# Up-projection weights by chunks of columns, three banks for the last outputs, background work behind the output projection

## What was changed

The weights w_up_conv and w_up_gate are laid out by pieces of 128 columns, in memory and on the chip. Groups 0 and 4 are loaded by four pairs of DMAs, each with a semaphore of its own, on which the step of its columns waits; the other groups are still loaded by one pair. The last four output projections go through three banks in turn instead of two, and VectorE multiplies them by the gate ahead of its step's convolution instead of behind it. In the first stage the square and the scale of the first tile of the next stage move from steps 15 and 17 to 8 and 10, those of the second from 18 and 20 to 15 and 17; GpSimd's part of the first goes ahead of the loads of group 4. The first part of w_down is issued behind the four accumulations of tiles 12 to 15 instead of ahead of them. In the mixer's slots TensorE does the background work behind the output projection, and VectorE does its part behind the last step of the recurrence.

```diff
-        at(w_in + i * 16384, "wc%d" % i, [128, 8, 512], BF16)
+        at(w_in + i * 16384, "wc%d" % i, [128, 4, 8, 128], BF16)
 ...
-SQ_AT = [(15, 18), (5, 11), (5, 11)]
-SCALE_AT = [(17, 20), (7, 13), (7, 13)]
+LAST_BANKS = ["0", "1", "7"]
+SQ_AT = [(8, 15), (5, 11), (5, 11)]
+SCALE_AT = [(10, 17), (7, 13), (7, 13)]
 
 def out_banks(T):
-    return ("3", "2") if T < 11 else ("0", "1")
+    if T < 11:
+        return ("3", "2")
+    n = 2 * (T - 11)
+    return LAST_BANKS[n % 3], LAST_BANKS[(n + 1) % 3]
 ...
 # pe_slot
-    pe_bg(e, B, S, F, tau)
     if tau >= 5:
         pe_O(e, B, S, F, tau - 5)
+    pe_bg(e, B, S, F, tau)
 ...
+def wait_up(e, S, m):
+    k, c = divmod(m, 4)
+    if k in (0, 4):
+        e.wait_ge(S["d_u%d%d" % (k, c)], 32)
+    else:
+        e.wait_ge(S["d_u%d" % k], 32)
 ...
 # pe_ffn
-                e.wait_ge(S["d_u%d" % (m // 4)], 32)
+                wait_up(e, S, m)
 ...
-                i = e.matmul(B["ps" + bu][:, :], wc[:, kc, cols(c)], B["hT0"][:, kc, :], start=kc == 0, stop=kc == 7)
+                i = e.matmul(B["ps" + bu][:, :], wc[:, c, kc, :], B["hT0"][:, kc, :], start=kc == 0, stop=kc == 7)
 ...
 # pe_tail, m == 0
+        e.wait_ge(S["free7"], F.up("7", "kv", NT - 1))
 ...
 # dve_slot
-    dve_bg(e, B, S, F, tau, c)
     if tau >= 1:
         dve_fin(e, B, S, F, tau - 1, c)
+    dve_bg(e, B, S, F, tau, c)
 ...
 # dve_ffn
         for m in range(NFF + 1):
+            if s == 0 and 3 <= m <= 6:
+                dve_x1_last(e, B, S, F, 9 + m)
             if m < NFF:
 ...
-            if s == 0 and 3 <= m <= 6:
-                dve_x1_last(e, B, S, F, 9 + m)
 ...
 # pool_slot, the last
-        pool_load_up(e, G, B, S, 0)
+        pool_load_up_chunks(e, G, B, S, 0)
 ...
 # pool_tail, ahead of the accumulations of tiles 12 to 15
-    e.wait_ge(S["cat"], NT)
-    e.wait_ge(S["hc"], NT)
-    e.dma_start(out=B["wdn_hi"][:, 0:7, :], in_=wdn_rows(G, 8, 15)).then_inc(S["d_dn0"], 16)
 ...
+def pool_load_up_chunks(e, G, B, S, k):
+    for c in range(4):
+        for kind, name in (("c", "w_upc"), ("g", "w_upg")):
+            e.dma_start(out=B["w%s%d" % (kind, k)][:, c].rearrange("p k n -> p (k n)"), in_=G[name][4 * k + c]
+                        ).then_inc(S["d_u%d%d" % (k, c)], 16)
 ...
 def pool_ffn(e, G, B, S, F, c):
+    e.wait_ge(S["cat"], NT)
+    e.wait_ge(S["hc"], NT)
+    e.dma_start(out=B["wdn_hi"][:, 0:7, :], in_=wdn_rows(G, 8, 15)).then_inc(S["d_dn0"], 16)
+    pool_rr(e, B, S, F, NT + 4, c)
+    pool_shift(e, B, S, F, NT + 4)
     e.wait_ge(S["d_x1r"], 64)
     e.wait_ge(S["full7"], F.up("7", "srT"))
-    pool_load_up(e, G, B, S, 4)
+    pool_load_up_chunks(e, G, B, S, 4)
     pool_load_up(e, G, B, S, 5)
 ...
-            pool_rr(e, B, S, F, X, c)
-            pool_shift(e, B, S, F, X)
+            if s >= 1:
+                pool_rr(e, B, S, F, X, c)
+                pool_shift(e, B, S, F, X)
```

More of the change, by code:

```diff
@@ L106 @@
        "s_rs3", "s_yo"]
-    + ["d_u%d" % k for k in range(6)] + ["d_dn0", "d_dn1", "d_gfin", "d_scf", "d_cfs", "d_rp", "d_ya0", "d_ya1", "d_yp0", "d_yp1"]
+    + ["d_u%d" % k for k in range(6)] + ["d_u0%d" % c for c in range(4)] + ["d_u4%d" % c for c in range(4)] + ["d_dn0", "d_dn1", "d_gfin", "d_scf", "d_cfs", "d_rp", "d_ya0", "d_ya1", "d_yp0", "d_yp1"]
     + ["u_init", "u_gelu", "u_bnd", "ysq", "yrs", "yo"]
@@ L213, in allocate @@
     for i in range(3):
-        at(w_in + i * 16384, "wc%d" % i, [128, 8, 512], BF16)
-        at(w_in + i * 16384 + 8192, "wg%d" % i, [128, 8, 512], BF16)
+        at(w_in + i * 16384, "wc%d" % i, [128, 4, 8, 128], BF16)
+        at(w_in + i * 16384 + 8192, "wg%d" % i, [128, 4, 8, 128], BF16)
     w_out = w_in + 6 * 8192
@@ L234, in allocate @@
         at(ht + i * 8192, "hT%d" % i, [128, 8, 512], BF16)
-    at(ht + 8192, "wc3", [128, 8, 512], BF16)
+    at(ht + 8192, "wc3", [128, 4, 8, 128], BF16)
     m1 = ht + 16384
@@ L238, in allocate @@
     at(m1 + 4096, "tab", [128, 2, 8, 64])
-    at(m1, "wg3", [128, 8, 512], BF16)
+    at(m1, "wg3", [128, 4, 8, 128], BF16)
     rot = m1 + 8192
@@ L276, in allocate @@
         at(st + 4096 * i, "xr%d" % i, [128, D])
-    at(st, "wc4", [128, 8, 512], BF16)
-    at(st + 8192, "wg4", [128, 8, 512], BF16)
+    at(st, "wc4", [128, 4, 8, 128], BF16)
+    at(st + 8192, "wg4", [128, 4, 8, 128], BF16)
     w0 = st + 16384
@@ L287, in allocate @@
         at(w0 + 4096 * i, "xr%d" % (i + 2), [128, D])
-    at(w0, "wc5", [128, 8, 256], BF16)
-    at(w0 + 4096, "wg5", [128, 8, 256], BF16)
+    at(w0, "wc5", [128, 2, 8, 128], BF16)
+    at(w0 + 4096, "wg5", [128, 2, 8, 128], BF16)
     m2 = w0 + 8192
@@ L780, in pe_ffn @@
             for kc in range(8):
-                i = e.matmul(B["ps" + bg][:, :], wg[:, kc, cols(c)], B["hT0"][:, kc, :], start=kc == 0, stop=kc == 7)
+                i = e.matmul(B["ps" + bg][:, :], wg[:, c, kc, :], B["hT0"][:, kc, :], start=kc == 0, stop=kc == 7)
             i.then_inc(S["full" + bg], 1)
@@ L850, in pe_ffn_bg @@
                 for kc in range(8):
-                    i = e.matmul(B["ps" + bank][:, n * NS:(n + 1) * NS], w[:, kc, cols(n % 4)], B["s_hT"][:, kc, :],
+                    i = e.matmul(B["ps" + bank][:, n * NS:(n + 1) * NS], w[:, n % 4, kc, :], B["s_hT"][:, kc, :],
                                  start=kc == 0, stop=kc == 7)
@@ L1769, in pool_load_up @@
         src = G[name][o // 128:(o + w) // 128].rearrange("q p n -> p q n")
-        e.dma_start(out=pieces(B["w%s%d" % (kind, k)]), in_=src).then_inc(S["d_u%d" % k], 16)
+        e.dma_start(out=B["w%s%d" % (kind, k)][:].rearrange("p c k n -> p c (k n)"), in_=src).then_inc(S["d_u%d" % k], 16)
+def pool_load_up_chunks(e, G, B, S, k):
[3 more added lines that the diff above has]
+                        ).then_inc(S["d_u%d%d" % (k, c)], 16)
 def wdn_rows(G, a, b):
@@ L1911, in _pieces, with _col_pieces @@
     return np.ascontiguousarray(np.concatenate(parts, axis=0))
+def _col_pieces(w):
+    c = w.reshape(8, 128, w.shape[1] // 128, 128)
+    return np.ascontiguousarray(c.transpose(2, 1, 0, 3)).reshape(-1, 128, 1024)
 def kernel(x_prompt, x_sample, c_prompt, c_sample, state_ret, state_lru_h, state_lru_conv, state_ffn_conv,
@@ L1927 @@
         "w_ada": _pieces(f(w_ada)[0]), "w_in": _pieces(f(w_in)[0]), "w_out": f(w_out)[0],
-        "w_upc": _pieces(f(w_up_conv)[0]), "w_upg": _pieces(f(w_up_gate)[0]), "w_dn": f(w_down)[0],
+        "w_upc": _col_pieces(f(w_up_conv)[0]), "w_upg": _col_pieces(f(w_up_gate)[0]), "w_dn": f(w_down)[0],
         "wr_bd": _blockdiag(f(w_r)[0]), "wi_bd": _blockdiag(f(w_i)[0]), "vfm": np.ascontiguousarray(vfm),
```

## The computation

```python
h = rmsnorm(x, g_mix) * (1 + scale_m) + shift_m
q, k, v, g_ret, x_lru, g_lru = split(h @ w_in)
ret_out = silu(g_ret) * groupnorm(retention(rotary(q), rotary(k), v))   # 4 heads of 128
lru_out = rg_lru(causal_dwconv(x_lru)) * gelu(g_lru)
x = x + gate_m * (concat(ret_out, lru_out) @ w_out)

h = rmsnorm(x, g_ffn) * (1 + scale_f) + shift_f
u, gv = h @ w_up_conv, h @ w_up_gate
f = (gelu(causal_dwconv(u)) * gv) @ w_down
y = rmsnorm(x + gate_f * f, g_final)
```

## The kernel as it stood

| | before |
|---|---|
| median of 3 runs | 1031.82 us |
| profiled execution | 1030.03 us |
| its span, on the slowest core | 1028.4 us |
| spans of the eight cores | 1017.5 to 1028.4 us |
| TensorE matmuls busy | 867.8 us (84%) |
| VectorE busy | 551.4 us (54%) |
| ScalarE busy | 429.3 us (42%) |
| GpSimd busy | 274.6 us (27%) |
| DMA moved | 108.94 MB, mean 106 GB/s |

### One profiled run, no edit

One profiled execution on the slowest core, in us unless ns is written; L12 is line 12 of the kernel. 1 busy time (PEld: TensorE's weight loads), 2 busy tenths in 40 slices (PEclk: granted clock), 3 DMA queues, 4 the chain that ended last, 5 costly groups with the idle time before them and its releaser, 6 DMA issues.

```text
span 1028.4 us, 16166 instructions; the slowest of 8 cores (1017.5 to 1028.4 us)
## 1 busy us (share of the span) xinstructions
PE 867.8 (84%) x5244; PEld 422.9 (41%) x5244; DVE 551.4 (54%) x992; ACT 429.3 (42%) x720; POOL 274.6 (27%) x392
## 2 busy tenths in 40 slices
PE   1355888888897888878898699999999899999994
PEld 1322544444443444433353244444445354444441
DVE  0151776676988488774464434664354644366622
ACT  3114676676677375562233123444232322243301
POOL 4121443543436344350011141101401003300001
PEclk9996898898999899999998799999998899999998
DMA  9999854155444265699999635100431102410034
GB/s 190 173 180 170 163 137 83 44 121 125 99 126 121 70 164 164 168 182 151 192 234 164 112 75 131 42 1 21 103 83 38 33 1 52 97 60 1 2 62 103
DMA packets 55410, 108.94 MB, mean 106 GB/s; under 512 B 10128, under 2 KB 20000, under 8 KB 55328
## 3 DMA queue, kind: packets, MB, share of 16 engines
q0 software_dynamic: 24144, 55.32, 34.4%
q1 hardware_dynamic: 31184, 52.59, 16.0%
HBM read 124.60 MB, written 21.82 MB: 142 GB/s over the span
## 4 chain that ended last, share of the span: by engine, by line
PE 51%; DMA 16%; DVE 12%; issue 8%; ACT 5%; POOL 5%; another core or an unknown queue 1%; DVEq 1%; SPq 0%; ACTq 0%; POOLq 0%
PE ps L803 12%; PE ps L777 11%; PE ps L781 10%; PE ps L563 4%; DMA sb_wada<-w_ada 4%; DMA sb_wg<-w_upg 4%; PE ps L667 4%; DMA sb_s_S<-st_ret 3%; DMA sb_yt<-x_scr 2%; POOL sb_h L1642 2%; ACT sb_ac L1055 2%; DMA sb_xr<-xp 2%; DVE sb_ac L1459 1%; PE ps L743 1%
## 5 line engine op out<-in xcount | busy, mean ns | idle before, releaser
L781 PE MATMUL ps<-sb_hT,sb_wg 128*128 128x512 bf16 x704 | 171.6, 387 | 19.3 <-DVE sb_aT L1469 17.9
L777 PE MATMUL ps<-sb_hT,sb_wc 128*128 128x512 bf16 x704 | 175.6, 395 | 8.6 <-DMA sb_wg<-w_upg 8.6
L1459 DVE SCALAR_TENSOR_TENSOR sb_ac<-ps,sb_vfm,sb_ac 128x511 f32<-128x511 f32 (+1 forms) x176 | 131.8, 749 | 85.8 <-ACT sb_ac L1055 69.3
L563 PE MATMUL ps<-sb_win,sb_hT 128*128 128x512 bf16 x512 | 127.2, 404 | 12.8 <-DMA sb_win<-w_in 6.5
L1054 ACT ACTIVATE sb_ucar<-ps 128x2 f32<-128x2 f32 x88 | 15.1, 172 | 242.7 <-PE ps L777 242.7
L781 PEld LDWEIGHTS ps<-sb_hT,sb_wg 128*128 128x128 bf16 x704 | 65.5, 99 | 118.4 <-issue 53.3
L777 PEld LDWEIGHTS ps<-sb_hT,sb_wc 128*128 128x128 bf16 x704 | 70.6, 101 | 97.1 <-issue 21.4
L803 PE MATMUL ps<-sb_wdn_hi,sb_aT 128*128 128x512 bf16 x448 | 101.9, 379 | 0.0
L1642 POOL TENSOR_TENSOR sb_h<-sb_xt,sb_sh_row 128x1024 bf16<-128x1024 f32 x28 | 68.8, 2458 | 61.5 <-DVE sb_xt L1169 61.2
L563 PEld LDWEIGHTS ps<-sb_win,sb_hT 128*128 128x128 bf16 x512 | 50.5, 102 | 79.4 <-issue 33.1
L1494 DVE TENSOR_TENSOR sb_yt<-ps,sb_gate_f 128x512 f32<-128x512 f32 x32 | 21.7, 690 | 113.7 <-PE ps L803 60.5
(11 more groups left out here) (248 smaller groups left out, 1274.5 us busy)
## 6 DMA issues: line engine op xcount, KB each, us to landing
sb_wada<-w_ada POOLq DMA_DIRECT2D x12, 1024.0 KB, 20.9
sb_tab<-c_rope SPq DMA_DIRECT2D x16, 512.0 KB, 7.0
sb_xt<-x_scr SPq DMA_DIRECT2D x16, 512.0 KB, 4.1
sb_yt<-x_scr POOLq DMA_DIRECT2D x16, 512.0 KB, 5.7
yp<-sb_yt SPq DMA_DIRECT2D x16, 512.0 KB, 5.3
sb_win<-w_in POOLq DMA_DIRECT2D x6, 1024.0 KB, 62.1
sb_xt<-xp SPq DMA_DIRECT2D x12, 512.0 KB, 4.8
sb_x1t<-xp POOLq DMA_DIRECT2D x12, 512.0 KB, 5.9
```

The costliest lines, as they stand in the source:

```text
L563: i = e.matmul(ps, hT[:, kc, cols(T % 4)], B["win%d" % j][:, kc, :], start=kc == 0, stop=kc == 7)
L777: i = e.matmul(B["ps" + bu][:, :], wc[:, kc, cols(c)], B["hT0"][:, kc, :], start=kc == 0, stop=kc == 7)
L781: i = e.matmul(B["ps" + bg][:, :], wg[:, kc, cols(c)], B["hT0"][:, kc, :], start=kc == 0, stop=kc == 7)
L1459: i = e.scalar_tensor_tensor(ac[:, sh:512], B["ps" + bu][:, 0:512 - sh], B["vfm"][:, o:o + 1], ac[:, sh:512], ALU.mult, ALU.add)
```

## Measured

Change in run time: -1.0%.

| | before | after |
|---|---|---|
| median of 4 runs | 1031.72 us | 1022.05 us (1019.07 to 1023.11) |
| ratio, with 95% interval | 1 | 0.9899 [0.9875, 0.9924] |
| profiled execution | 1030.03 us | 1021.21 us |
| its span, on the slowest core | 1028.4 us | 1019.6 us |

The kernel became 9.7 us faster, not 24 us; 1,022 us lies outside the range.

The account below looks back on a forecast made before the run. TensorE was taken to bound the kernel (84% busy overall); some 30 us of hand-over losses, limited to 22 us by the last weights, plus 2 us in the mixer made 24 us: 1,008 us, range 998 to 1,020.

Parts of the forecast that it names:

- The hand-over, 22 us forecast: Mixer to first feed-forward stage: some 30 us of waits and lower clock, of which 22 us to be had by w_down's landing.
- the issues move to about 518 us, so the weights land near 567 us: Last w_down loads: issues from 533.98 to about 518 us, landing from near 582 to near 567 us, down-projection near 568 us.
- The wait of 4.78 us for the first group: First up-projection group: a chunk a quarter the size lands long before; 3.5 us counted, including faster matmuls behind it.
- VectorE's retention product: Last retention transpose, the step after the first-group wait: still waits for VectorE, busy with the scan until about 459 us.
- The 6.8 us for banks: Last three output projections wait 2.26 us each for a bank; third bank and earlier gate multiplication remove all 6.8 us.
- The 3.8 us for group 4: TensorE's wait for group 4 of the up-projection weights: all 3.8 us go.
- The 10.9 us for VectorE: Waits for VectorE's product, nearly all from ScalarE behind a late reload of x; squares at steps 8 and 15 save 9 us.
- this limit: The down-projection needs the last weights, landing 44.6 us after issue, near 582 us; so not all some 30 us can be had.
- The mixer, 2 us forecast: Mixer slots from 5 on: background work behind the output projection hides some waits for the transposed x, 2 us.
- the 11.8 us of waits for the transposed x: Mixer: TensorE's waits for the transposed x, 11.8 us in all, some hidden only in slots from 5 on; 2 us.
- the clock at the hand-over: Hand-over: matmuls at the lower clock behind each gap, about 8 us, part of the some 30 us.
- The other side: Mixer: later background work holds banks 5 and 6, 2 us in eleven slots; full DMA rings give nothing: 1,040 us; slower 0.05.

## Afterwards

### Why the prediction had the direction right and the size wrong

**The main cause.** The 9.7 us (ratio 0.9899) come from the order of the background work in the mixer's slots. That order alone, put into the kernel before, gave 0.9902 [0.9866, 0.9937]; all the rest of the change without it gave 0.998 [0.9956, 1.0005]. It ended the mixer earlier: slot 15 and the first load of up-projection weights (group 0), which waits for the first matmuls of that slot, came 9.2 and 9.0 us earlier (means of eight cores), and the last weights and the down-projection followed. The prediction had the shares the other way round: 2 us for the order, 22 us for the hand-over to the feed-forward part. So the direction was right by luck in the main: what the forecast rested on gave next to nothing, and what it put at 2 us carried the gain.

**The hand-over, 22 us forecast: the step that failed is "the issues move to about 518 us, so the weights land near 567 us".** It took the landing to be the issue plus 44.6 us, and the issue of the last groups to move from 534 us with w_down's place in the queue, without a sum for the 518 us. Measured on the slowest core, the issues began at 526.3 us and the last weights landed at 580.2 us. The reason: the DMA engines are full from soon after the first issue of group 0 on (share 1.05 to 1.07 in both kernels, but for a dip to 0.79 over 10 us before the change and to 0.89 over 5 us after it). In them the order of the loads moved who waits, not when the last byte was there. It shows twice. First, on the core with the longest span, group 4 of the up-projection weights, whose issue stands in front of the last loads of w_down, was issued 97.0 us behind the first issue of group 0 before (437.0 to 534.0 us) and after (429.3 to 526.3 us), and in the mean of eight cores 97.7 and 95.9 us. The accumulations of tiles 12 to 15 did land 7.6 us earlier by that measure on this core, but the stores of x1 behind them, now beside w_down, took longer and gave it back: the last of them 11.8 us instead of 4.1 us, the median 10.6 us instead of 7.2 us. Second, with w_down ahead of the accumulations again the changed kernel took just as long (0.9892 [0.9864, 0.992]), and its last weights landed 147.2 us behind the first issue; the changed kernel's 149.4 us, the old kernel's 145.9 us. Bytes do move it: with seven eighths of the last load left out, and TensorE's work as it was, they landed 134.8 us behind the first issue, and the ratio to the kernel before fell from 0.9899 to 0.9773.

The Trainium skill has the rule under "DMA: Bandwidth & Descriptors": by "Issuing engines are not separate DMA queues", transfers of all issuing engines run on the same 16 DMA engines and interleave, and by "Queues, rings and completion order" each of these takes turns between its queues. The stores agree: with w_down in GpSimd's queue, SyncE's stores went from 7.2 to 10.6 us instead of standing behind the whole load.

**TensorE's waits at the hand-over: each was rightly named, and they were not the bound.** The wait of 4.78 us for the first group went, and one for VectorE's retention product came in its place, 4.34 us instead of 1.79 us, as forecast in kind. The 6.8 us for banks went. The 3.8 us for group 4 became 1.3 us. The 10.9 us for VectorE became 3.3 us, but ScalarE now stands 9.5 us waiting for the reload of x1 at step 15, and TensorE waits 10.0 us for the gate's row behind it, 0.8 us before: the wait moved with the square. What was won in sum ended at the wait for w_down: none before, 15.8 us now. Before the change the last weights landed 5.9 us ahead of the down-projection (mean of eight cores), now 0.6 us ahead. That slack was all that the hand-over could give. The landing came 3.5 us later behind the first issue and took part of it, and the rest of the kernel, which now begins at the lower clock behind the wait, took 1.6 us longer (mean of eight cores): about nothing was left. The forecast had named this limit and then moved it by a sum of issue times.

**The mixer, 2 us forecast: mis-sized.** Slots 5, 6 and 7 together went from 68.9 to 59.9 us and the next seven from 179.4 to 175.3 us; slot 15 began 9.2 us earlier. Three things were mis-sized or left out. Of the 11.8 us of waits for the transposed x that I summed, 4.5 us stood in slots 5, 7 and 9, and I counted 2. The same wait stood in three more slots under other lines than the one that I summed, ahead of whatever background work came first: 1.7 us in slot 6, 1.9 us in slot 10, 1.8 us in slot 11. All six, 9.9 us, are gone after the change. And a wait, followed by background matmuls of 16 and 17 columns, was followed by the lower clock: in slot 7 the 16 matmuls of the output projection took 5.67 us, and 3.45 us with the projection in front. The slot's granted clock was 0.86 before (0.60 from 242 to 249 us) and 1.00 after, so the slot lost 4.1 us (24.4 to 20.3 us) with a wait of 1.74 us. I had counted the clock at the hand-over and not here. The Trainium skill says under "TensorE: Matmul & The Clock Gate", "Part 1: The HAM clock gate", that "the default state is throttled, and activity releases the throttle"; the two slots agree with it, 0.86 with the wait and 1.00 without. The order also has a price that I didn't see: slots 0 to 4, which have no output projection to put into the wait, took 116.0 to 117.2 us in the kernels with both orders (means of eight cores), 116.3 us with VectorE's alone, 114.4 us with TensorE's alone and 114.7 us before. VectorE's order might be left as it was in those slots; that was not tried.

**The other side** (background work holding banks against the next slot) was real where the order of one engine alone was moved. With VectorE's order alone the kernel took 1.0057 [1.0032, 1.0082] of the time, with TensorE's alone 0.993 [0.9908, 0.9953]: either way one engine's background work waits for the other's, 1.65 us instead of 0.48 us for a bank's copy in slot 7 in the first, 9.3 us instead of 4.4 us in all for the gate's eviction in the second. With both moved, TensorE's input projection waited 5.4 us for that eviction.

**Not settled.** Whether the DMA engines themselves or the memory behind them limit the rate in this stretch was not tried. Nor was the split of what the hand-over would give if the bytes came earlier.

### What to carry to other kernels

Where the DMA engines are full from a first issue to a last landing, as here, take the start of what needs the last byte as the first issue plus the bytes' time (144.4 to 149.4 us in the seven kernels that move all the bytes); here issue order, chunks and banks could win at most the slack between landing and use. To win more, start the stream earlier or move fewer bytes.

In a slot with a short wait ahead of thin matmuls, put the dense independent matmuls into the wait: price the wait with the clock behind it (1.74 us of waiting went with 4.1 us of slot here), look for it under every line that can come first, and look whether the partner engine's part of the work has to move along, and in which slots.

### What the runs showed of the hardware

GpSimd's queue (q0), which casts and accumulates, moved its bytes at half the rate of SyncE's (q1) per engine time. The changed kernel's page, its DMA queues (packets, MB, share of 16 engines' span):

```profile
q0 software_dynamic: 24336, 55.32, 35.2%
q1 hardware_dynamic: 31184, 52.59, 16.2%
```

With the span of 1019.6 us that is 55.32 MB in 359 us, 154 GB/s, against 52.59 MB in 165 us, 318 GB/s. The bytes are counted as they are written: the sizes of GpSimd's issues at their destination add up to 55.31 MB. Of these some 38.5 MB are weights that are float32 in memory and bfloat16 on the chip, so about 94 MB were read. By the bytes read the rate is an estimated 261 GB/s, so more than half of the difference lies in which side is counted. That the read side sets the rate was not tried.
